# Weaving the stages of a pipelined decoder trunk unit by unit, with two more matmul stages in the pipeline

**Trace summary.** The page is one execution under the profiler, slowest core; times in us unless marked ns, Lnnn a source line. Parts: engine busy times, 40 slices in busy tenths (PEclk is TensorE's granted clock), DMA queues, the critical chain, the costliest instruction groups (busy, mean ns, idle before and its releaser), DMA issues.

```text
span 2980.3 us, 47518 instructions; the slowest of 8 cores (2964.7 to 2980.3 us)
## 1 busy us (share of the span) xinstructions
PE 2679.6 (90%) x16975; PEld 1556.6 (52%) x16975; DVE 1235.8 (41%) x2728; ACT 745.9 (25%) x1460; POOL 212.0 (7%) x273
## 2 busy tenths in 40 slices
PE   3586999999779899999977899999888989999996
PEld 2453555555555455655544455555465545555543
DVE  1655232333674523233366424232476452424245
ACT  2525101111630610110154510101262061010122
POOL 1010101000000000101000000101000000000000
PEclk9697999999989899999988999999998999999985
DMA  9466435444124133444210343435212122321202
GB/s 187 73 93 97 61 53 82 68 64 58 22 30 78 29 57 57 71 79 64 30 23 8 57 73 54 68 57 82 40 23 37 22 38 35 43 37 21 36 23 92
DMA packets 188476, 165.52 MB, mean 56 GB/s; under 512 B 5267, under 2 KB 149067, under 8 KB 188218
## 3 DMA queue, kind: packets, MB, share of 16 engines
q0 software_dynamic: 165200, 137.77, 31.7%
q1 hardware_dynamic: 23050, 24.72, 2.9%
HBM read 291.39 MB, written 10.67 MB: 101 GB/s over the span
## 4 chain that ended last, share of the span: by engine, by line
PE 80%; DVE 6%; ACT 5%; issue 5%; DMA 2%; SPq 2%; DVEq 0%; ACTq 0%; POOL 0%; POOLq 0%
PE ps L960 21%; PE ps L966 21%; PE ps L979 20%; PE ps L948 6%; PE ps L935 4%; PE ps L899 2%; ACT sq L1033 2%; DMA wsl<-w_ada 2%; SPq L1492 1%; PE ps L992 1%; ACT hT L1061 1%; PE ps L802 1%; PE ps L772 1%; DVE small L1328 1%; DVE tmp L1213 1%
## 5 line engine op out<-in xcount | busy, mean ns | idle before, releaser
L960 PE MATMUL ps<-hT,wsl 128*128 128x512 bf16 (+3 forms) x3520 | 691.2, 340 | 0.0
L966 PE MATMUL ps<-hT,wsl 128*128 128x512 bf16 (+3 forms) x3520 | 687.3, 338 | 0.0
L1388 DVE TENSOR_TENSOR wk<-ps,sq 128x512 bf16<-128x512 f32 (+3 forms) x440 | 257.8, 588 | 953.5 <-PE ps L966 942.9
L979 PE MATMUL ps<-wk,wsl 128*128 128x512 bf16 (+3 forms) x3520 | 627.5, 341 | 23.6 <-DVE xT L1228 17.7
L1114 ACT ACTIVATE sq<-ps 128x512 bf16<-128x512 f32 (+3 forms) x440 | 225.4, 515 | 1433.2 <-PE ps L960 1433.1
L1228 DVE SCALAR_TENSOR_TENSOR xT<-ps,mod,xT 128x512 f32<-128x512 f32 (+2 forms) x640 | 405.0, 642 | 332.3 <-PE ps L979 247.2
L979 PEld LDWEIGHTS ps<-wk,wsl 128*128 128x128 bf16 x3520 | 346.3, 99 | 297.4 <-issue 31.6
L966 PEld LDWEIGHTS ps<-hT,wsl 128*128 128x128 bf16 x3520 | 345.1, 98 | 271.4 <-issue 2.4
L960 PEld LDWEIGHTS ps<-hT,wsl 128*128 128x128 bf16 x3520 | 343.4, 98 | 272.5 <-issue 4.6
L1033 ACT ACTIVATE sq<-xT 128x512 bf16<-128x512 f32 (+3 forms) x360 | 167.8, 535 | 445.8 <-PE ps L802 282.5
L948 PE MATMUL ps<-wk,wsl 128*128 128x512 bf16 (+3 forms) x1280 | 232.2, 343 | 8.8 <-DVE xT L1228 6.4
(11 more groups left out here) (99 smaller groups left out, 1191.6 us busy)
## 6 DMA issues: line engine op xcount, KB each, us to landing
wsl<-w_ada POOLq DMA_DIRECT2D x96, 512.0 KB, 11.5
wsl<-ffn_w_gate POOLq DMA_DIRECT2D x44, 512.0 KB, 7.4
wsl<-ffn_w_up POOLq DMA_DIRECT2D x44, 512.0 KB, 8.5
wsl<-ffn_w_down POOLq DMA_DIRECT2D x44, 512.0 KB, 7.7
xT<-xp SPq DMA_DIRECT2D x16, 512.0 KB, 9.7
wsl<-gmlp_w_in POOLq DMA_DIRECT2D x16, 512.0 KB, 10.2
yp<-arena SPq DMA_DIRECT2D x16, 512.0 KB, 2.6
wsl<-pool_w_out POOLq DMA_DIRECT2D x8, 512.0 KB, 7.9
```

Of the source, the lines that this page charges most:

```text
L960: ins = pe.matmul(ps[:, pg, 0:n], wcols(("gate", i, t))[:, k, fc * 128:(fc + 1) * 128], hT[:, k, span(b)], start=k == 0, stop=k == 7)
L966: ins = pe.matmul(ps[:, pu, 0:n], wcols(("up", i, t))[:, k, fc * 128:(fc + 1) * 128], hT[:, k, span(b)], start=k == 0, stop=k == 7)
L979: ins = pe.matmul(ps[:, p, 0:n], wrows(tile)[:, kk % 2, oc * 128:(oc + 1) * 128], wk[:, kk, span(b)], start=kk == 0, stop=kk == nk - 1)
L1388: dve.tensor_tensor(out=wk[:, wc, span(b)], in0=ps[:, banks.place.get(("up", i, t, fc, b), 0), 0:n], in1=sq[:, sq_ring.place.get(("silu", ...
```

**Old kernel.**

| | before |
|---|---|
| median of 3 runs | 2982.1 us (2978.57 to 3023.35) |
| the profiled execution | 2981.87 us, span of its slowest core 2980.3 us |
| PE (TensorE matmul) busy | 2679.6 us, 90% of the span |
| DVE (VectorE) busy | 1235.8 us, 41% |
| ACT (ScalarE) busy | 745.9 us, 25% |
| chain of waits that ended last | PE 80%, DVE 6%, ACT 5%, issue 5%, DMA 2% |
| PE busy within the FFN, 1043 to 1341 us | all of it, at a granted clock of 1.00 |
| granted TensorE clock, mean of the slowest core | 0.942 of full speed |

**Task.**

```python
D_MODEL, SEQ, DEPTH, D_FF = 1024, 2048, 4, 2816
def _run_group(x, c, ...):
    for i in range(DEPTH):
        sh1, sc1, g1, sh2, sc2, g2 = _adaln(c, w_ada[i], b_ada[i])      # silu(c) @ w + b
        h = _rmsnorm(x, norm_mix[i]) * (1 + sc1) + sh1
        if i % N_MIXERS == 0:
            out = _pool_mixer(h_ext, valid, w_grp[j], scale[j], pool_w_out[j])
        else:
            u, v = split(h @ gmlp_w_in[j])
            out = (u * (tril(w_s) @ layernorm(v) + b_s)) @ gmlp_w_out[j]
        x = x + g1 * out
        h = _rmsnorm(x, norm_ffn[i]) * (1 + sc2) + sh2
        x = x + g2 * ((silu(h @ ffn_w_gate[i]) * (h @ ffn_w_up[i])) @ ffn_w_down[i])
    return _rmsnorm(x, norm_final), ...
```

**Change tried.** Within a step of the pipeline, the stages now yield after each unit (an output tile of 128 channels, a channel chunk of a norm, a token tile), and `weave` orders the units of all stages by the fraction of the step at which each is due, later stages first at equal fractions. Norm sums, squares, scale and shift become stages' units of their own. In odd layers u and the first gate/up tile become stages; in even layers the first gate/up tile does. The two pipelines of an odd layer become one of 12 stages; "later" is a stage that does nothing. At the start, the first 8 adaLN tiles take all 8 weight slots before anything else, and each consumed slot is loaded at once from a fixed list; x tiles of blocks 2 to 4 wait for some of those loads. The matmuls, the activations and their sizes stay the same; some two-bank PSUM buffers become two of one bank. The core of the diff:

```diff
+def weave(parts):
+
+
+    turns = [(lo + (hi - lo) * (u + 0.5) / n, k) for k, (units, n, lo, hi) in enumerate(parts) for u in range(n)]
+    for _, k in sorted(turns):
+        next(parts[k][0], None)
+
+
 def walk(p, cfg, plan):
 
 
     order = cfg.order
     ada = {"layer": 0, "next": 0}
+    loaded = set()
 
     def load(tile):
-        plan.get(tile)
-        p.load(tile)
+        if tile not in loaded:
+            loaded.add(tile)
+            plan.get(tile)
+            p.load(tile)
 
     def free(tile):
         plan.put(tile)
+
+    early = [("grp", 0, 0)] + [("ada", 0, t) for t in range(8, 12)] + [("out", 0, t) for t in range(4)]
+    early += [("ada", 0, t) for t in range(12, 24)]
 
     def ada_pop(n=1):
         for _ in range(n):
@@ -218,6 +236,8 @@
                 p.ada_scale(i, 0)
             if t == 19:
                 p.ada_scale(i, 1)
+            if i == 0 and early:
+                load(early.pop(0))
             ada["layer"], ada["next"] = (i + 1, 0) if t == 23 else (i, t + 1)
 
     def ada_need(i, m):
@@ -228,173 +248,243 @@
         if ada["layer"] <= i:
             ada_pop(n)
 
-    def pipeline(stages, i, first=0):
+    def ada_part(i, n):
+        for _ in range(n):
+            ada_ahead(i, 1)
+            yield
+
+    def pipeline(stages, i=None, ada_steps=()):
 
         for step in range(len(order) + len(stages) - 1):
-            if i is not None and step >= first:
-                ada_ahead(i, 2)
-            for k, stage in enumerate(stages):
+            parts = []
+            for k in reversed(range(len(stages))):
                 if 0 <= step - k < len(order):
-                    stage(order[step - k])
+                    parts += stages[k](order[step - k])
+            if step in ada_steps:
+                parts.append((ada_part(i, 4), 4, 0.5, 1.0))
+            weave(parts)
+
+    def each(n, lo=0.0, hi=1.0):
+
+        return lambda units: lambda b: [(units(b), n(b) if callable(n) else n, lo, hi)]
+
+    def tiles(b):
+        return len(cfg.parts(b))
 
...
+    def squares(key):
+        def units(b):
+            if (key, b) not in begun:
+                for c in range(8):
+                    p.norm_square(key, b, c)
+                    yield
+        return units
+
+    def sums(key):
+        def units(b):
             if (key, b) not in begun:
                 begun.add((key, b))
-                p.norm_a(key, b)
-        return stage
-
-    def later(b):
-        pass
+                for c in range(8):
+                    p.norm_sum(key, b, c)
+                    yield
+        return units
+
+    def norm_a(key):
+        return lambda b: [(squares(key)(b), 8, 0.0, 0.85), (sums(key)(b), 8, 0.12, 0.95)]
...
+        def root(b):
             ada_need(i, 3 * wh + 1)
-            p.norm_b(i, wh, b)
-        return stage
+            p.norm_rstd((i, wh), b)
+            yield
+
+        def scaled(b):
+            for c in range(8):
+                p.norm_scale(i, wh, b, c)
+                yield
+
+        def shifted(b):
+            for c in range(8):
+                p.norm_shift(i, wh, b, c)
+                yield
+        return lambda b: [(root(b), 1, 0.0, 0.02), (scaled(b), 8, 0.03, 0.85), (shifted(b), 8, 0.12, 0.95)]
...
+    def v_rows(i):
+        late = []
+
+        def units(b):
+            if b == order[0]:
+                for t in range(4):
+                    load(("v", i, t))
+                plan.v_sample(i)
+                p.v_sample(i)
+                yield
             for tt in cfg.tiles(b):
-                if tt == 0:
-                    for t in range(4):
-                        load(("v", i, t))
                 plan.v(i, tt)
                 p.v_rows(i, tt)
                 late.append(tt)
                 if len(late) > 2:
                     p.v_mix(i, late.pop(0))
-        return stage
-
-    def v_rest(i, late):
-        while late:
-            p.v_mix(i, late.pop(0))
-        plan.v_sample(i)
-        p.v_sample(i)
-        for t in range(4):
-            free(("v", i, t))
+                yield
+            if b == order[-1]:
+                for t in range(4):
+                    free(("v", i, t))
+                while late:
+                    p.v_mix(i, late.pop(0))
+                    yield
+        return each(lambda b: tiles(b) + 2 * (b == order[-1]))(units)
...
     def u(i):
-        for t in range(4):
-            load(("u", i, t))
-            p.u_tile(i, t)
-            free(("u", i, t))
-            ada_ahead(i + 1, 1)
+        def units(b):
+            for oc in range(8):
+                if b == order[0] and oc % 2 == 0:
+                    load(("u", i, oc // 2))
+                p.u_tile(i, oc, b)
+                if b == order[-1] and oc % 2:
+                    free(("u", i, oc // 2))
+                yield
+        return each(8)(units)
...
+    def gates(i):
+
+        def units(b):
+            if b == order[0]:
+                load(("gate", i, 0))
+                load(("up", i, 0))
+            for fc in range(2):
+                p.gate_up(i, 0, 0, fc, b)
+                yield
+        return each(2)(units)
 
     def ffn(i):
         for gi, grp in enumerate(cfg.ffn_groups):
             for t in grp:
-                load(("gate", i, t))
-                load(("up", i, t))
-                p.gate_up(i, gi, t)
+                if t:
+                    load(("gate", i, t))
+                    load(("up", i, t))
+                    for fc in range(2):
+                        for b in order:
+                            p.gate_up(i, gi, t, fc, b)
                 free(("gate", i, t))
                 free(("up", i, t))
                 ada_ahead(i + 1, 2)
             if gi < len(cfg.ffn_groups) - 1:
                 for b in order:
-                    down(i, gi)(b)
+                    for unit in down(i, gi)(b):
+                        pass
                 ada_ahead(i + 1, 1)
-        return down(i, len(cfg.ffn_groups) - 1)
+        return each(8)(down(i, len(cfg.ffn_groups) - 1))
...
     plan.start()
     p.start()
-    load(("grp", 0, 0))
-    xload(0)
+    for t in range(8):
+        load(("ada", 0, t))
+    p.load_pmat()
+    at_once(fetch(0))
     p.condition()
-    xload(1)
-    norm_a((0, 0))(0)
-    xload(2)
-    norm_a((0, 0))(1)
+    weave(norm_a((0, 0))(0))
     p.columns()
-    ada_need(0, 1)
-    p.load_pmat()
+    ada_pop(4)
+    at_once(fetch(1))
+    weave(norm_a((0, 0))(1))
+    ada_pop(4)
+    before = each(tiles)(fetch)
     for i in range(cfg.DEPTH):
         n1 = [norm_a((i, 0)), norm_b(i, 0)]
-        n2 = [norm_a((i, 1)), norm_b(i, 1)]
+        n2 = [norm_a((i, 1)), norm_b(i, 1), gates(i)]
         if i == 0:
             plan.pool(i)
             p.pool_prep(i)
-            pipeline([xload] + n1 + [pool(i), later, outproj(i)] + n2, i, 6)
+            pipeline([before] + n1 + [pool(i), later, outproj(i)] + n2, i, (4, 5, 6, 7))
         elif i % 2 == 0:
             plan.pool(i)
             p.pool_prep(i)
-            pipeline([before] + n1 + [pool(i), outproj(i)] + n2, i)
+            pipeline([before] + n1 + [pool(i), outproj(i)] + n2)
         else:
             plan.gmlp(i)
             p.gmlp_prep(i)
-            late = []
-            pipeline([before] + n1 + [v_rows(i, late)], i)
-            v_rest(i, late)
-            u(i)
-            pipeline([outproj(i)] + n2, i)
+            pipeline([before] + n1 + [v_rows(i), later, u(i), later, later, outproj(i)] + n2)
         ada_need(i, 5)
         if i == 0:
             p.history()
         before = ffn(i)
-    pipeline([before, norm_a("fin"), final], None)
+    pipeline([before, norm_a("fin"), each(1)(final)])
...
+        def norm_sum(key, b, c):
             n = blocks[b].n
             p = bank(("norm", key, b), (sg.rstd_new, (key, b, 0)), keep=True)
+            q = sq_ring.place.get(("norm", key, b, c), 0)
             w.wait_ge(*sg.ones_new.last())
-            for c in range(8):
-                q = sq_ring.place.get(("norm", key, b, c), 0)
-                w.wait_ge(*sg.sq_new.at("norm", key, b, c))
-                ins = pe.matmul(ps[:, p, 0:n], ones_m[:, :], sq[:, q, 0:n], start=c == 0, stop=c == 7)
-                if c < 7:
-                    ins.then_inc(*sg.sq_read.up(key, b, c))
-            ins.then_inc(*sg.acc.up("norm", key, b))
-
-        def norm_b(i, wh, b):
-            banks.drop(("norm", (i, wh), b))
+            w.wait_ge(*sg.sq_new.at("norm", key, b, c))
+            ins = pe.matmul(ps[:, p, 0:n], ones_m[:, :], sq[:, q, 0:n], start=c == 0, stop=c == 7)
+            if c < 7:
+                ins.then_inc(*sg.sq_read.up(key, b, c))
+            else:
+                ins.then_inc(*sg.acc.up("norm", key, b))
+
+        def norm_rstd(key, b):
+            banks.drop(("norm", key, b))
...
+        def x_late(b, tile):
+            w.wait_ge(*sg.slot_in[plan.slot.get(tile, 0)].at(tile))
+            x_tiles(b)
...
         def pool_prep(i):
+            if i == 0:
```

(157 more changed lines are left out.)

230 lines of the change are left out of this document (97 added, 133 removed).

**Estimate beforehand.** PE was taken to set the time, with idle where layers meet and at the start. Gains of 100 + 30 + 35 = 165 us, cut to 155 us for late weights, gave 2827 us, range 2755 to 2935 us.

**Outcome.** Run time went down by 2.7%.

The changed kernel took 2903.94 us against 2980.37 us: the ratio is 0.9732, with an interval of 0.9692 to 0.9772, so it is faster by 2.7%. The forecast was 2827 us, so about half of the gain that was forecast came. Some executions, whatever the kernel, run with a lower granted clock on a whole die and take up to 15% longer; ratios and profiles here are of the others, while medians are over all executions.

What follows compares the result with a forecast made beforehand.

Steps and rivals of the forecast that it cites:

- PE idle time saved in the three joints: Where layers meet: two thirds of 150 us of PE idle is saved, 100 us; a third stays where pipelines fill and drain.
- PE busy time saved in them by a higher granted clock: Same stretches, granted clock 0.87 to 0.93: about 629 us of PE work some 10% below full is 63 us; half, 30 us.
- start: Kernel start: eight adaLN tiles ahead spare about three waits, with woven order 45 us less the delay of x: 35 us taken.
- end: End of the kernel: hardly changes; no term in the sum.
- lost where weights arrive late: Late weights, four output tiles behind v: some of the 165 us is lost, leaving 155 us.
- a matter of order and not of work: Where layers meet: no engine is full, PE's queue stands behind one stage's chain while another block's matmuls wait; 150 us idle.
- two thirds of the idle time in the gated-MLP joints: One share for all stretches where layers meet: woven matmuls fill two thirds of PE's idle time, 100 of 150 us together.
- less the delay of x: At the start: the delay of x lowers the 45 us expected from adaLN loads and woven order to 35 us.
- The gate stage: Where layers meet: gate matmuls that ran dense before move between the links of the chains; no size of its own.
- The rival: Pipeline steps: units due by fraction cost about 75 waits of 5 us, 375 for 265 us idle; near 3090 us; slower 0.07.

**Why the direction was right and the size about twice too large.**

The joints are the places where layers meet, from the last gate-times-up product of one layer to the fourth FFN tile of the next; times of joints and of the start are middle cores of the eight.

| term of the sum, us | forecast | measured |
|---|---|---|
| PE idle time saved in the three joints | 100 | 26 |
| PE busy time saved in them by a higher granted clock | 30 | 32 |
| start | 35 | 24 |
| end | about 0 | 13 |
| lost where weights arrive late | 10 | not seen by itself |

The first two rows are measured on core 3, whose traces have every matmul: its idle time in the joints was 51.7, 50.0 and 51.9 us and is 51.9, 24.8 and 50.9 us. Of the 32 us, about 2 are two adaLN tiles that moved out of a joint.

**What made it faster.** The weaving of units. With the stages run one after the other and everything else of the change kept, the kernel took 2972.72 us, 0.9978 of the time before; woven it took 2903.94 us, 0.9732. The prediction said that PE's idle time at the joints is a matter of order and not of work, and for the pooling layer this is shown: the same matmuls and activations took 290.1 us in place of 336.4 us when only the order of the units changed. Between the kernels before and after, PE's idle time in that joint fell from 50.0 to 24.8 us, the 22.1 us for which the mixing matmul had waited for copies on ACT went away, and the granted clock rose from 0.91 to 0.98 of full speed, which took 17 us off PE's busy time. The prediction's terms for this joint, two thirds of 50 us and half of what the clock cost there, come to about 44 us; 42.7 us were measured. That they agree so closely is luck: the idle time gave 25 us, not 33, and the clock 17, not 11.

**The step that failed: two thirds of the idle time in the gated-MLP joints.** The prediction took one share for all joints, and so about 67 us of idle time and 19 us of clock for those into layers 1 and 3. They gave 7.6 and 9.5 us, nearly all of it busy time; the idle time of about 52 us each stayed. Weaving is worth nothing there as the kernel stands (426.3 and 421.4 us woven, 424.7 and 422.6 unwoven). One cause is the LayerNorm of the v tiles: matmul on PE, statistics on DVE, Ln and Exp on ACT, a bias on DVE, a scaled copy on ACT, and only then is the PSUM pair free. In the woven order this chain is followed on ACT's queue by the squares that PE's next norm sum needs, so that a v tile can cost a round trip of all three engines: in the joint into layer 1 PE waited 34.7 us for squares woven, 12.9 us unwoven, and 17.3 us woven with the LayerNorm of these tiles left out. Without that LayerNorm the two joints fell to 396.1 and 391.8 us, by 30 us each, and weaving became worth 13.6 and 11.5 us there. So the chain took 25 us of weaving's worth, of about 69 us by which these joints fell short. For the other 44 us the cause stays open: even without the chain PE stood idle 32 us in each of these joints, woven, and the share of two thirds was taken from no row. The Trainium skill, page "Perfetto Trace Analysis", section "Tensor Engine Instruction (MATMUL, LD_WEIGHTS)", says that ACT and DVE take their work strictly in order; the trace agrees for ACT, which stood still for 3.69 us before the Ln at 762.10 us and ran the squares only behind the chain.

A first version of this reading was too narrow. If the chain's place at the head of the queue had been all, putting it later in the step would have won the time back. It took 47 us more per joint: over the run PE waited 41 us less for squares, but the next v tile's matmul now waited for the copy out of PSUM, 98.9 us in place of 6.7, and the granted clock fell (0.90 in place of 0.96 in the joint into layer 1). The chain holds PE by whichever resource it keeps: a place in a queue or a pair of banks. Which banks the ring gave in each case was not looked at, and whether single banks for v would allow the chain to stand later was not tried.

**The start: 35 us forecast, 24 us measured on the middle core.** The forecast was that loading eight adaLN tiles ahead spares about three waits. PE's waits for adaLN tiles, 34.8 us before, did go away, but others took their place: on core 3 PE's idle time at the start only fell from 109.1 to 105.6 us, and the rest of its gain there is busy time at a granted clock of 0.91 in place of 0.87. The reordered loads put the small load of pool_scale behind five x tiles in SP's queue, and on the slowest core DVE waited 25.27 us for it, PE 30.2 us for DVE. With that load ahead of the x tiles the start fell by another 27 us and the kernel took 2873.49 us. The prediction had only "less the delay of x" for this. And the loads did nothing by themselves: with them but without the weaving the start took 399.1 us, against 394.2 before, as PE then waited 60.5 us for x tiles in place of 35.4.

**The gate stage: counted as a gain, measured as a loss.** The prediction had gate matmuls as work to put between the links of the chains. With the stage taken out, the joints got shorter by 6.7, 3.7 and 3.4 us and the start by 14 us (ratio 0.9639 to the kernel before). Run after the pipeline, the tile's matmuls for the first blocks can start while the last block's norm is still being made; as a stage, each block's gate matmuls wait for that block's norm (19.1 us in 20 waits), and such a wait is gone without it.

**The end: "hardly changes", measured 13 us less.** It fell from 135.0 to 122.0 us, and stays at 133.3 us unwoven: the weaving again.

**The rival**, that units due by fraction would make every engine wait once a step and end near 3090 us, did not come about as a whole; the waits for squares in the steps with v tiles are of its kind. Its count was also too high: the changed kernel's pipelines have 64 steps, not about 75, and 64 waits of 5 us are 320 us, which would have ended near 3037 us.

The forecast was 155 us. The median core's span fell by 97 us (2977.1 to 2880.4 us); the metric, the slowest core, gained 76 us, because the cores now spread over 36 us in place of 16. Between the fastest and the slowest core, 26 us of that come from the start (358 to 384 us) and 10 us from the joints into layers 2 and 3, which took 5 us more each on three of the cores.

**What to carry to other kernels.**

Before stages are woven, count the hops between engines in each unit. Here the pooling joint, where a copy on one engine stands between matmuls, gained 46 us from weaving; a chain of four hops per small tile took the gain in the gated-MLP joints, and moving it within the step only moved the wait to another resource, PSUM. Before work is added to a pipeline as a stage, ask whether it runs beside the pipeline's tail anyway; the gate tile's did, and as a stage it cost 3 to 7 us per joint. When loads are put ahead, look at what small load now stands behind them in the same queue. And add up idle time and clock one joint at a time: a sum that comes out right can hide two terms that do not.

**What was not expected of the hardware.**

A load queued on SP behind five x tiles of 512 KB was issued only when they had been, 38.2 us after the first of them began (58.97 to 97.18 us, core 4 after the change), and the small load itself then took 6.00 us to issue; issued ahead of them it took 0.68 us. These two lines of the SP queue are from the kernel with pool_scale first, core 2 (start, length, what):

```profile
61.23 0.68 SPq L1583 DMA_DIRECT2D arena<-pool_scale  x1
62.01 34.47 SPq L1566 DMA_DIRECT2D xT<-xp  x5
```

Before and after the change each FFN part took the same time on all eight cores to within 1 us, and each joint to within 7 us; the start differed by up to 26 us from core to core (358 to 384 us after the change). The three longest starts are those of the cores that waited longest for the gate stage's up weights: 16.1, 10.9 and 5.4 us at starts of 383.6, 377.3 and 374.3 us; the shortest start, 357.8 us, has no such wait. With that stage out, no core waited for them and the starts lay within 8 us. Why some cores got these weights later than others was not tried.
